# Two products per weight tile instead of three in the MLP of a 256-token block pair on one Trainium2 core

## The chip, the cores and the metric

The kernel runs on one core of one Trainium2 chip. The metric is the device time of one launch in microseconds; the runs shown are three, and a profiled execution stands beside them.

## The reference, cut to what matters

Two transformer blocks follow each other on 256 tokens of width 2048, in float32. The first is a gated convolution with attention, the second an attention with adaptive modulation, pooling and an MLP. The change is in the MLP of the second block alone:

```
def squared_relu_mlp(h, w_up, w_down):
    return jnp.square(jax.nn.relu(h @ w_up)) @ w_down

hm = modulate(rms_norm_2(x, norm_mlp_w[layer]), sh_m, sc_m)
x = x + g_m * squared_relu_mlp(hm, w_mlp_up[layer], w_mlp_down[layer])
...
return rms_norm_2(x, final_norm_w)
```

`w_up` is 2048 x 8192 and `w_down` 8192 x 2048.

## The kernel before, in words

**Tiles and units.** Activations lie with features on the 128 partitions and the 256 tokens along the free axis (P = 128, T = 256, KT = 16 feature tiles). A unit is one output tile of 128 features: 16 weight tiles of 128 x 128, each multiplied with one of the 16 tiles of the activation. Its weights come from HBM in two halves of 512 KB (8 weight tiles each) into a ring of four slots (`raw`), so the ring holds two units.

**Three products.** Float32 values are split in two parts of type fp32r, a high one and a low one. ScalarE copies a half from `raw` to `hi` (line 700), VectorE subtracts to get `lo` (line 1016). An activation tile holds its high part in columns 0 to 255 and its low part in columns 256 to 511 of `actA` or `actB`. For each weight tile TensorE makes three products of 256 columns into the first half of one bank of PSUM, G[0] or G[1] by turns: hi times high (line 388), lo times high (389), hi times low (390). `half_unit` (376) waits for the lo part of its half, and its first half for the bank's evacuation two units back; the 24th product of each half counts `w_used`.

**The MLP.** It has 4 groups. A group is 16 up units (2048 hidden features, from `actA` into `actB`), then 16 down units (from `actB`, added up in `acc`, in the last group put with the gate into `resid`). TensorE's order is that of the units (lines 668 to 679); the first down unit waits product by product for the tiles of `actB`. So there are 128 units with 16 weight tiles each, 2048 weight tiles.

**ScalarE** runs through one iteration for each unit (969 to 987). In an up unit u: copy the first half of unit u+2 to `hi` (once unit u has used that slot), wait for the tile of `actB` of unit u-1, wait for unit u's last product, evacuate the bank with Relu to `t4` (711, counts `evac_done`), square `t4` into the high part of `actB` (977), copy the second half of unit u+2 to `hi`. In a down unit only the two copies to `hi` are there, and in the last group a square for the final norm (858).

**VectorE** runs through one iteration for each unit too (1408 to 1446). In an up unit u: subtract for the first half of unit u+2, wait for `evac_done`, multiply `t4` by itself (1415), subtract for the second half of unit u+2 (it waits for ScalarE's second copy), subtract to get the low part of the tile of `actB` (`low`, 1028, counts `inB`). In a down unit u: subtract for the first half, add the bank to `acc` (1423) or the last group's two operations (1425, 1426), subtract for the second half. All engines work strictly in the order of their code, and each `own` or `seq` waits for the engine's own last result.

**SyncE** loads half n of the weights as soon as the low part of half n-4 is done (line 253). Iterations of the loops are counted by the table LAPS; a wait in a loop computes its value in registers first.

Of the kernel before, what the change touches and what calls it, by code (L numbers as in the profile page):

```python
# [7 lines left out]
ALU = mybir.AluOpType  # L8
ACT = mybir.ActivationFunctionType
# [5 lines left out]
P = 128  # L15
T = 256
# [19 lines left out]
RING = 4  # L36
# [5 lines left out]
for _name, _n in (("gain1", 16), ("conv_w", 24), ("conv_gain", 8), ("attn_gain", 8), ("q_gain", 1), ("k_gain", 1),  # L42
# [17 lines left out]
    "act w_out": {"nt": 4, "nt_hi": 4, "sqs": 4, "sq_ready": 4, "hi_done": 8, "chunk": 1, "ada_copied": 1},  # L60
    "act q": {"p_turned": 4, "p_copied": 4, "chunk": 1, "ada_copied": 1, "hi_done": 4, "values": 2, "nt_hi": 2, "tile": 2, "es_ready": 2, "probs_ready": 8},
    "act w_out_2": {"sqs": 4, "sq_ready": 4, "hi_done": 8},
    "act up": {"nt_hi": 2, "hi_done": 4},
    "act down": {"hi_done": 4},
    "act last down": {"hi_done": 4, "sqs": 2, "sq_ready": 2},
    "dve heads": {"head": 1, "seq": 4, "negmax_ready": 1, "lo_done": 8, "probs_scaled": 1, "sum": 2, "sum_taken": 2, "ms_ready": 1, "norm": 1, "diag_ready": 1, "qk_ready": 1, "z": 1, "chunk": 1, "ada_added": 1},
# [1 line left out]
    "dve w_out": {"seq": 4, "nt_ready": 4, "lo_done": 8, "nt": 4, "inC": 4, "sqs": 4, "sq_added": 4, "chunk": 1, "ada_added": 1},  # L68
    "dve q": {"p_turned": 4, "p_copied2": 4, "rot": 2, "seq": 14, "rope_done": 2, "qr_ready": 2, "nt": 2, "inB": 2, "scores": 8, "negmax_ready": 2, "lo_done": 4, "tile": 2, "probs_scaled": 8, "chunk": 1, "ada_added": 1},
    "dve w_out_2": {"lo_done": 8, "sqs": 4, "sq_added": 4},  # L70
    "dve up": {"seq": 2, "lo_done": 4, "nt": 2, "inB": 2},
    "dve down": {"lo_done": 4},
    "dve last down": {"seq": 2, "lo_done": 4, "sqs": 2, "sq_added": 2},
}


# [35 lines left out]
def program(nc, t_in, out):  # L112
    with ExitStack() as ctx:
# [3 lines left out]
        def sem(name):  # L117
            return ctx.enter_context(nc.semaphore(name))
# [116 lines left out]
        rot_ready, rope_done = sem("rot_ready"), sem("rope_done")  # L235
        pooled_ready, pool_ready = sem("pooled_ready"), sem("pool_ready")
        sink_ready, acc_zero = sem("sink_ready"), sem("acc_zero")
        out_ready, out_sent = sem("out_ready"), sem("out_sent")
        dve_seq, act_seq = sem("dve_seq"), sem("act_seq")

# [132 lines left out]
        def _(pe):  # L373
            turn = Turns()

            def half_unit(at, j, half, x, ready=None, ready_base=0):
                slot = (2 * j + half) % RING
                pe.wait_ge(lo_done, at.unit(j, 1 + half, 2))
                if half == 0 and not (isinstance(at.i, int) and at.base + j < 2):
                    pe.wait_ge(evac_done, at.unit(j, -1))  # L380
                bank = G[j % 2][:, 0:T]
                for n in range(KT // 2):
                    k = half * KT // 2 + n
                    if ready is not None:
                        pe.wait_ge(ready, ready_base + k + 1)
                    cols = slice(n * P, (n + 1) * P)

                    pe.matmul(bank, hi[:, slot, cols], x[:, k, 0:T], start=(k == 0), stop=False, skip_group_check=True)  # L388
                    pe.matmul(bank, lo[:, slot, cols], x[:, k, 0:T], start=False, stop=False, skip_group_check=True)  # L389
                    m = pe.matmul(bank, hi[:, slot, cols], x[:, k, T:2 * T], start=False, stop=(k == KT - 1),  # L390
                                  skip_group_check=True)
                m.then_inc(w_used, 1)

            def unit(at, j, x, ready=None, ready_base=0, ada=None):
                half_unit(at, j, 0, x, ready, ready_base)
                if ada is not None:
                    ada_rows(ada)
                half_unit(at, j, 1, x, ready, ready_base)

            def ada_rows(q):  # L400

# [266 lines left out]
            def pair_units(laps, base, x, ready=None, ready_base=0):  # L668
                with turn.lap(pe, laps, "pe mlp") as i:
                    for j in range(2):  # L670
                        unit(At(base, 2, i), j, x, ready, ready_base)


            for g in range(MLP_GROUPS):
                base = U_MLP + 2 * KT * g
                pair_units(8, base, actA, inA if g == 0 else None, 2 * KT)
                unit(At(base + KT), 0, actB, inB, KT * (2 + g))
                unit(At(base + KT), 1, actB)
                pair_units(7, base + KT + 2, actB)
            total_sums(3)  # L680
            broadcast()
# [3 lines left out]
        def _(act):  # L685
            turn = Turns()

            def own(event):

                act.wait_ge(event, turn.next(event.name))  # L690
# [15 lines left out]
            def evacuate(at, j, dst, func=ACT.Copy):  # L706

                act.wait_ge(w_used, at.unit(j, 2, 2))
                if not (isinstance(at.i, int) and at.base + j < 1):
                    act.wait_ge(evac_done, at.unit(j))  # L710
                act.activation(dst, G[j % 2][:, 0:T], func).then_inc(evac_done, 1)  # L711
                evacuated(at, j)
# [256 lines left out]
            for g in range(MLP_GROUPS):  # L969
                base = U_MLP + 2 * KT * g  # L970
                with turn.lap(act, 8, "act up") as i:
                    for j in range(2):
                        at = At(base, 2, i)
                        split(at, j, 0)
                        act.wait_ge(inB, i * 2 + (KT * (2 + g) + j - 1))
                        evacuate(at, j, t4[:, j], ACT.Relu)
                        act.activation(actB[:, bass.ds(i * 2 + j, 1), 0:T], t4[:, j:j + 1], ACT.Square).then_inc(nt_hi, 1)
                        own(nt_hi)
                        split(at, j)
                last = g == MLP_GROUPS - 1  # L980
                with turn.lap(act, 7 if last else 8, "act last down" if last else "act down") as i:
                    for j in range(2):
                        at = At(base + KT, 2, i)
                        split(at, j, 0)
                        split(at, j)
                        if last:
                            square(at, j, (sq[:, j:j + 1], resid[:, bass.ds(i * 2 + j, 1)]))
# [5 lines left out]
        def _(dve):  # L993
# [3 lines left out]
            def own(event):  # L997

                dve.wait_ge(event, turn.next(event.name))
# [4 lines left out]
            def seq(ins):  # L1004

                ins.then_inc(dve_seq, 1)
                dve.wait_ge(dve_seq, turn.next("seq"))

            def tt(dst, a, b, op):
                return dve.tensor_tensor(dst, a, b, op)  # L1010

            def split(at, j, half=1):

                slot = (2 * j + half) % RING
                dve.wait_ge(hi_done, at.unit(j, 5 + half, 2))
                tt(lo[:, slot], raw[:, slot], hi[:, slot], ALU.subtract).then_inc(lo_done, 1)
                own(lo_done)

            def summed(at, j):

                dve.wait_ge(w_used, at.unit(j, 2, 2))
                dve.wait_ge(evac_done, at.unit(j))
                return G[j % 2][:, 0:T].rearrange("p (a t) -> p a t", a=1)

            def evacuated(at, j):
                dve.wait_ge(evac_done, at.unit(j, 1))
# [381 lines left out]
            for g in range(MLP_GROUPS):  # L1408
                base = U_MLP + 2 * KT * g
                with turn.lap(dve, 8, "dve up") as i:  # L1410
                    for j in range(2):
                        at, u = At(base, 2, i), bass.ds(i * 2 + j, 1)
                        split(at, j, 0)
                        evacuated(at, j)
                        seq(tt(t4[:, 2 + j], t4[:, j], t4[:, j], ALU.mult))
                        split(at, j)
                        low(actB[:, u, 0:T], actB[:, u, T:2 * T], t4[:, 2 + j:3 + j], inB)

                def down(at, j, u, splits, gate):
                    if splits:  # L1420
                        split(at, j, 0)
                    if gate is None:
                        tt(acc[:, u], acc[:, u], summed(at, j), ALU.add).then_inc(evac_done, 1)
                    else:
                        seq(tt(t4[:, 2 + j:3 + j], acc[:, u], summed(at, j), ALU.add))
                        dve.scalar_tensor_tensor(resid[:, u], t4[:, 2 + j:3 + j], gate, resid[:, u], ALU.mult,
                                                 ALU.add).then_inc(evac_done, 1)
                    if splits:
                        split(at, j)
                    if gate is not None:  # L1430
                        add_squares(j)

                if g == 0:
                    dve.wait_ge(acc_zero, 1)
                if g < MLP_GROUPS - 1:
                    with turn.lap(dve, 8, "dve down") as i:
                        for j in range(2):
                            down(At(base + KT, 2, i), j, bass.ds(i * 2 + j, 1), True, None)
                else:
                    with turn.lap(dve, 7, "dve last down") as i:  # L1440
                        for j in range(2):
                            down(At(base + KT, 2, i), j, bass.ds(i * 2 + j, 1), True,
                                 adav[:, 0, bass.ds(i * 2 + G_M + j, 1)])
                    for j in range(2):
                        k = KT - 2 + j
                        down(At(UNITS - 2), j, slice(k, k + 1), False, adav[:, 0, G_M + k:G_M + k + 1])
# [111 lines left out]
```

## Time and profile before

| | |
|---|---|
| three runs | 1846.96, 1847.7, 1849.94 us, median 1847.7 us |
| the profiled execution, its own time | 1844.44 us |
| its span | 1842.8 us |
| mean granted TensorE clock | 0.968 |
| busy: PE, DVE, ACT | 1701.0 us (92%), 1028.3 us (56%), 769.5 us (42%) |
| DMA, mean | 203 GB/s |

The span is the time from the first to the last instruction that was recorded; the execution's own time has 1.6 us more around it. PE's busy time counts overlapping products once and says nothing of how close the array is to its peak.

### The profile page before, as it was taken

Reading aid. Unit: us, or ns where it says so; the run is one execution under the profiler, and the core shown is the slowest. Engines: PE = TensorE matmul, PEld = TensorE weight load, DVE = VectorE, ACT = ScalarE, POOL = GpSimd, SP = SyncE. Lnnn points to the kernel's source line nnn. Section 1 sums busy time; section 2 is a strip of 40 time slices with the busy share of each in tenths; the row PEclk is TensorE's granted clock in tenths of the full one; section 3 lists DMA queues with packets and bytes.
Section 4 is the critical chain, followed back from the end, with each engine's and each line's share of the span. In section 5 each row is a group of like instructions: output and inputs, shape, how many; then the busy total and the mean of one; then the engine's idle time right before and its main releaser. Section 6 shows DMA issues by size and latency. Waiting matters only on the chain.

```text
span 1842.8 us, 38184 instructions
## 1 busy us (share of the span) xinstructions
PE 1701.0 (92%) x13630; PEld 1582.0 (86%) x13630; DVE 1028.3 (56%) x1539; ACT 769.5 (42%) x1086; POOL 31.4 (2%) x48
## 2 busy tenths in 40 slices
PE   3899999899989997988889859999999999999996
PEld 3788888788877877866779859999999999999996
DVE  5445454455556557556665575545554555455565
ACT  5344444334333334444434435434543454345442
POOL 0000000000000000000000000000000000000000
PEclk9899999899998999999999969999999999999998
DMA  7677777588775774654235515555555555555552
GB/s 307 244 267 249 263 262 256 205 290 299 282 275 192 284 279 148 216 193 179 81 116 171 178 62 182 182 182 182 182 183 182 182 183 183 182 182 182 183 182 91
DMA packets 88336, 374.19 MB, mean 203 GB/s; under 512 B 10256, under 2 KB 10768, under 8 KB 75488
## 3 DMA queue, kind: packets, MB, share of 16 engines
q1 hardware_dynamic: 87120, 369.54, 58.0%
q0 software_dynamic: 1168, 4.00, 0.7%
q8 instruction: 31, 0.51, 0.1%
q14 instruction: 17, 0.14, 0.0%
HBM read 371.40 MB, written 2.10 MB: 203 GB/s over the span
## 4 chain that ended last, share of the span: by engine, by line
issue 74%; PE 11%; DVE 11%; ACT 4%; DVEq 1%; POOL 0%; ACTq 0%; DMA 0%; POOLq 0%
DVE lo L1010 3%; PE G L388 3%; PE G L389 2%; PE G L390 2%; ACT hi L693 2%; PE M L594 1%; DVE sm L1291 1%; DVE blk L1304 1%; DVE blk L1010 1%; ACT blk L929 1%; DVE blk L1312 1%; PE S L568 1%; PE S L647 1%; ACT sq L858 0%; DVE t L1057 0%
## 5 line engine op out<-in xcount | busy, mean ns | idle before, releaser
L1010 DVE TENSOR_TENSOR lo<-raw,hi 128x1024 fp32r<-128x1024 f32 x496 | 607.7, 1225 | 439.3 <-ACT hi L693 403.1
L388 PE MATMUL G<-actA,hi 128*128 128x256 f32 x2368 | 690.7, 292 | 32.5 <-DVE actA L1010 31.9
L693 ACT ACTIVATE hi<-raw 128x1024 fp32r<-128x1024 f32 x496 | 525.2, 1059 | 399.5 <-PE G L390 381.0
L389 PE MATMUL G<-actA,lo 128*128 128x256 f32 x2368 | 675.9, 285 | 0.0
L390 PE MATMUL G<-actA,hi 128*128 128x256 f32 x2368 | 675.5, 285 | 0.0
L388 PEld LDWEIGHTS G<-actA,hi 128*128 128x128 f32 x2368 | 459.7, 194 | 91.5 <-issue 73.3
L389 PEld LDWEIGHTS G<-actA,lo 128*128 128x128 f32 x2368 | 460.4, 194 | 0.3
L390 PEld LDWEIGHTS G<-actA,hi 128*128 128x128 f32 x2368 | 459.9, 194 | 0.0
L388 PE MATMUL G<-actB,hi 128*128 128x256 f32 x1536 | 440.8, 287 | 3.0 <-DVE actB L1010 3.0
L389 PE MATMUL G<-actB,lo 128*128 128x256 f32 x1536 | 437.6, 285 | 0.0
L390 PE MATMUL G<-actB,hi 128*128 128x256 f32 x1536 | 437.2, 285 | 0.0
L388 PEld LDWEIGHTS G<-actB,hi 128*128 128x128 f32 x1536 | 297.8, 194 | 17.1 <-issue 11.7
L389 PEld LDWEIGHTS G<-actB,lo 128*128 128x128 f32 x1536 | 298.0, 194 | 0.2
L390 PEld LDWEIGHTS G<-actB,hi 128*128 128x128 f32 x1536 | 297.8, 194 | 0.0
L711 ACT ACTIVATE W<-G 128x256 f32<-128x256 f32 x80 | 30.7, 384 | 187.9 <-PE G L390 186.2
L410 PE MATMUL ADA<-ada_raw,cpad 128*32 128x512 f32 x768 | 100.9, 605 | 0.0
L711 ACT ACTIVATE t<-G 128x256 f32<-128x256 f32 x64 | 24.6, 384 | 118.5 <-PE G L390 118.5
L1010 DVE TENSOR_TENSOR t<-t 128x256 f32<-128x256 f32 x64 | 27.3, 426 | 43.5 <-ACT t L711 43.5
L1010 DVE TENSOR_TENSOR actB<-t,actB 128x256 f32 (+1 forms) x88 | 37.5, 426 | 22.9 <-DVE lo L1010 20.8
L858 ACT ACTIVATE sq<-resid 128x256 f32 (+1 forms) x48 | 20.1, 418 | 69.0 <-DVE resid L1393 48.4
L437 PE MATMUL M<-W,ones 128*128 128x256 f32 x28 | 12.2, 525 | 34.1 <-DVE W L1037 34.1
L344 POOL TENSOR_TENSOR rr<-ms,neg_half 128x4 f32<-128x4 f32 x15 | 15.2, 1013 | 1524.6 <-DVE ms L1042 1524.6
(161 smaller groups left out, 935.0 us busy)
## 6 DMA issues: line engine op xcount, KB each, us to landing
raw<-stream_dram SPq DMA_DIRECT2D x496, 512.0 KB, 3.4
ada_raw<-w_ada_dram SPq DMA_DIRECT2D x96, 1024.0 KB, 6.2
x_tok<-x_tok_dram SPq DMA_DIRECT2D x1, 2048.0 KB, 7.9
resid<-xT_dram SPq DMA_DIRECT2D x1, 2048.0 KB, 10.5
ctx_tok<-ctx_tok_dram SPq DMA_DIRECT2D x1, 2048.0 KB, 17.9
W<-ctxT_dram POOLq DMA_DIRECT2D x16, 128.0 KB, 5.7
out_dram<-resid SPq DMA_DIRECT2D x4, 512.0 KB, 2.6
ada_raw<-pool_w_dram POOLq DMA_DIRECT2D x1, 1024.0 KB, 4.9
```

The costliest lines, as they stand in the source:

```text
L388: pe.matmul(bank, hi[:, slot, cols], x[:, k, 0:T], start=(k == 0), stop=False, skip_group_check=True)
L389: pe.matmul(bank, lo[:, slot, cols], x[:, k, 0:T], start=False, stop=False, skip_group_check=True)
L390: m = pe.matmul(bank, hi[:, slot, cols], x[:, k, T:2 * T], start=False, stop=(k == KT - 1), skip_group_check=True)
L410: m = pe.matmul(ADA[32 * g:32 * g + 32, :], cpad[:, 4 * q + g, :], ada_raw[:, q % 2, g, :], start=(q == 0), stop=(q == 3), tile_position=( ...
L568: pe.matmul(bank[:, 0:T], q, kT[rows, s, :], start=True, stop=False, skip_group_check=True)
L594: m = pe.matmul(M[64 * h:64 * h + 64, 0:T], v[:, k % 2, g:g + 64], turned[:, h, k, :], start=(k == 0), stop=(k == 3), tile_position=(0, 64 ...
L647: x = pe.matmul(S[m][:, 0:T], pool_w[:, g, k, m * P:(m + 1) * P], pooled[:, k, :], start=(k == 0), stop=(k == 1), skip_group_check=True)
L693: return act.activation(dst, src, ACT.Copy)
L711: act.activation(dst, G[j % 2][:, 0:T], func).then_inc(evac_done, 1)
L858: act.activation(src[0], src[1], ACT.Square).then_inc(sq_ready, 1)
L929: act.activation(probs[:, c], S[c][:], ACT.Exp, bias=sm[:, 8 + c:9 + c], scale=HD2 ** -0.5, accum_out=sm[:, 20 + c:21 + c]).then_inc(probs ...
L1010: return dve.tensor_tensor(dst, a, b, op)
```

## The change

In the MLP, `pair_unit` takes the place of `unit`. For each weight tile it makes one product of hi with all 512 columns of the activation tile (high and low part side by side, into both halves of the bank) and one of lo with the 256 columns of the high part, into the first half. It waits once, at its start, for both low halves of the weights and for the bank. Since the result lies in two halves of a bank, they are added outside TensorE. In an up unit ScalarE copies the second half to `t4` and counts `half_out`; VectorE adds the first half, then takes max(t, 0) times t in one operation and counts `nt_ready`; ScalarE waits for that and makes the high part of `actB`; only then does it make its second copy to `hi`. In a down unit VectorE makes one more addition. The columns per weight tile stay 768.

```
-    "act up": {"nt_hi": 2, "hi_done": 4},
+    "act up": {"half_out": 2, "nt": 2, "nt_hi": 2, "hi_done": 4},
-    "dve up": {"seq": 2, "lo_done": 4, "nt": 2, "inB": 2},
-    "dve down": {"lo_done": 4},
-    "dve last down": {"seq": 2, "lo_done": 4, "sqs": 2, "sq_added": 2},
+    "dve up": {"half_out": 2, "nt_ready": 2, "lo_done": 4, "nt": 2, "inB": 2},
+    "dve down": {"seq": 2, "lo_done": 4},
+    "dve last down": {"seq": 4, "lo_done": 4, "sqs": 2, "sq_added": 2},
@@ TensorE
+            def pair_unit(at, j, x, ready=None, ready_base=0):
+                pe.wait_ge(lo_done, at.unit(j, 2, 2))
+                pe.wait_ge(evac_done, at.unit(j, -1))
+                bank = G[j % 2]
+                for k in range(KT):
+                    slot, n = (2 * j + k // 8) % RING, k % 8
+                    if ready is not None:
+                        pe.wait_ge(ready, ready_base + k + 1)
+                    cols = slice(n * P, (n + 1) * P)
+                    pe.matmul(bank[:], hi[:, slot, cols], x[:, k, :], start=(k == 0), stop=False, skip_group_check=True)
+                    m = pe.matmul(bank[:, 0:T], lo[:, slot, cols], x[:, k, 0:T], start=False, stop=(k == KT - 1),
+                                  skip_group_check=True)
+                    if n == 7:
+                        m.then_inc(w_used, 1)
@@
-                        unit(At(base, 2, i), j, x, ready, ready_base)
+                        pair_unit(At(base, 2, i), j, x, ready, ready_base)
...
-                unit(At(base + KT), 0, actB, inB, KT * (2 + g))
-                unit(At(base + KT), 1, actB)
+                pair_unit(At(base + KT), 0, actB, inB, KT * (2 + g))
+                pair_unit(At(base + KT), 1, actB)
@@ ScalarE, up unit
                         split(at, j, 0)
                         act.wait_ge(inB, i * 2 + (KT * (2 + g) + j - 1))
-                        evacuate(at, j, t4[:, j], ACT.Relu)
-                        act.activation(actB[:, bass.ds(i * 2 + j, 1), 0:T], t4[:, j:j + 1], ACT.Square).then_inc(nt_hi, 1)
-                        own(nt_hi)
+                        act.wait_ge(w_used, at.unit(j, 2, 2))
+                        copy(t4[:, j], G[j % 2][:, T:2 * T]).then_inc(half_out, 1)
+                        own(half_out)
+                        high(actB[:, bass.ds(i * 2 + j, 1), 0:T], t4[:, 2 + j:3 + j])
                         split(at, j)
@@ VectorE, up unit
                         split(at, j, 0)
+                        dve.wait_ge(half_out, turn.next("half_out"))
+                        dve.wait_ge(evac_done, at.unit(j))
+                        tt(t4[:, j], t4[:, j], G[j % 2][:, 0:T], ALU.add).then_inc(evac_done, 1)
                         evacuated(at, j)
-                        seq(tt(t4[:, 2 + j], t4[:, j], t4[:, j], ALU.mult))
+                        dve.scalar_tensor_tensor(t4[:, 2 + j], t4[:, j], 0.0, t4[:, j], ALU.max, ALU.mult).then_inc(nt_ready, 1)
+                        own(nt_ready)
                         split(at, j)
                         low(actB[:, u, 0:T], actB[:, u, T:2 * T], t4[:, 2 + j:3 + j], inB)
@@ VectorE, down unit
+                    second = G[j % 2][:, T:2 * T].rearrange("p (a t) -> p a t", a=1)
                     if gate is None:
-                        tt(acc[:, u], acc[:, u], summed(at, j), ALU.add).then_inc(evac_done, 1)
+                        seq(tt(acc[:, u], acc[:, u], summed(at, j), ALU.add))
+                        tt(acc[:, u], acc[:, u], second, ALU.add).then_inc(evac_done, 1)
                     else:
-                        seq(tt(t4[:, 2 + j:3 + j], acc[:, u], summed(at, j), ALU.add))
+                        seq(tt(t4[:, j:j + 1], acc[:, u], summed(at, j), ALU.add))
+                        seq(tt(t4[:, 2 + j:3 + j], t4[:, j:j + 1], second, ALU.add))
                         dve.scalar_tensor_tensor(resid[:, u], t4[:, 2 + j:3 + j], gate, resid[:, u], ALU.mult,
                                                  ALU.add).then_inc(evac_done, 1)
```

## Rows read from the trace of the kernel before

**Rows 1.** The page: busy time by engine, and the clock in 40 slices of the span.

```profile
PE 1701.0 (92%) x13630; PEld 1582.0 (86%) x13630; DVE 1028.3 (56%) x1539; ACT 769.5 (42%) x1086; POOL 31.4 (2%) x48
...
PEclk9899999899998999999999969999999999999998
```

**Rows 2.** Windows; stretch and length, PE, PEld, DVE, ACT, POOL busy (instructions), clock, DMA.

```profile
1360.00:1400.00 40.00, 40.00 (x336) 40.00 (x335) 20.96 (x23) 16.35 (x17) 0.00 (x0) 1.00 0.57 185
```

**Rows 3.** Timeline of ScalarE in down units: start, duration, instruction, idle time before it.

```profile
1381.80 1.06 ACT L693 ACTIVATE hi<-raw 128x1024 fp32r<-128x1024 f32 x1 [1.82 <-PE G L390]
1384.68 1.06 ACT L693 ACTIVATE hi<-raw 128x1024 fp32r<-128x1024 f32 x1 [1.82 <-PE G L390]
```

**Rows 4.** Timeline of TensorE in an up unit, two products that follow each other.

```profile
1300.00 0.28 PE L389 MATMUL G<-actA,lo 128*128 128x256 f32 x1
1300.12 0.28 PE L390 MATMUL G<-actA,hi 128*128 128x256 f32 x1
```

**Rows 5.** Timeline of TensorE: a plain float32 product of 256 columns, in two passes.

```profile
738.35 0.31 PEld L537 LDWEIGHTS M<-W,blk 128*128 128x128 f32 x2
738.46 0.59 PE L537 MATMUL M<-W,blk 128*128 128x256 f32 x2
```

**Rows 6.** Timeline of TensorE's weight loads, the first two of a half unit.

```profile
87.17 0.19 PEld L388 LDWEIGHTS G<-actA,hi 128*128 128x128 f32 x1
...
87.28 0.19 PEld L389 LDWEIGHTS G<-actA,lo 128*128 128x128 f32 x1
```

**Rows 7.** Timeline of TensorE where the granted clock is the lower one.

```profile
965.18 0.38 PE L389 MATMUL G<-actB,lo 128*128 128x256 f32 x1
...
965.39 0.28 PE L390 MATMUL G<-actB,hi 128*128 128x256 f32 x1
```

**Rows 8.** Timeline of ScalarE and VectorE in one up unit, the rows of TensorE left out.

```profile
1301.23 0.39 ACT L711 ACTIVATE t<-G 128x256 f32<-128x256 f32 x1 [1.90 <-PE G L390]
...
1301.75 0.42 ACT L977 ACTIVATE actB<-t 128x256 f32 x1
1302.20 1.06 ACT L693 ACTIVATE hi<-raw 128x1024 fp32r<-128x1024 f32 x1
1303.30 1.23 DVE L1010 TENSOR_TENSOR lo<-raw,hi 128x1024 fp32r<-128x1024 f32 x1 [1.22 <-ACT hi L693]
1304.04 1.06 ACT L693 ACTIVATE hi<-raw 128x1024 fp32r<-128x1024 f32 x1 [0.77 <-PE G L390]
1304.79 0.43 DVE L1010 TENSOR_TENSOR actB<-t,actB 128x256 f32 x1 [0.27 <-DVE lo L1010]
1305.34 1.23 DVE L1010 TENSOR_TENSOR lo<-raw,hi 128x1024 fp32r<-128x1024 f32 x1
```

**Rows 9.** Timeline of VectorE in an up unit after which the loop turns.

```profile
1483.35 0.43 DVE L1010 TENSOR_TENSOR actB<-t,actB 128x256 f32 x1 [0.34 <-DVE lo L1010]
1484.19 1.23 DVE L1010 TENSOR_TENSOR lo<-raw,hi 128x1024 fp32r<-128x1024 f32 x1 [0.41 <-DVE actB L1010]
```

**Rows 10.** Timeline of VectorE in a down unit of the last group.

```profile
1745.48 0.48 DVE L1426 SCALAR_TENSOR_TENSOR resid<-t,adav,resid 128x256 f32 x1 [0.16 <-DVE t L1010]
```

**Rows 11.** Timeline of VectorE (three rows) and ScalarE (the last) in the norm.

```profile
1085.63 0.48 DVE L1057 SCALAR_TENSOR_TENSOR t<-resid,scale_m,M 128x256 f32<-128x256 f32 x1
1086.14 0.35 DVE L1063 TENSOR_SCALAR t<-t,adav 128x256 f32<-128x256 f32 x1
...
1087.05 0.35 DVE L1063 TENSOR_SCALAR t<-t,adav 128x256 f32<-128x256 f32 x1
...
1087.50 0.42 ACT L693 ACTIVATE actA<-t 128x256 fp32r<-128x256 f32 x1 [0.49 <-DVE t L1063]
```

**Rows 12.** Groups of instructions from 1000 us on: the additions of the down units.

```profile
L1010 DVE TENSOR_TENSOR acc<-acc,G 128x256 f32 x48 | 20.2, 421 | 36.0 <-PE G L390 36.0
```

**Rows 13.** The page: costliest groups, the first product of each weight tile from actB.

```profile
L388 PE MATMUL G<-actB,hi 128*128 128x256 f32 x1536 | 440.8, 287 | 3.0 <-DVE actB L1010 3.0
```

**Rows 14.** Windows: a stretch with waits in the second block's attention, same columns as rows 2.

```profile
780.00:820.00 40.00, 32.98 (x270) 24.02 (x264) 25.48 (x53) 16.08 (x32) 0.00 (x0) 1.00 0.49 181
```

More of the change, by code:

```diff
@@ L237, in program @@
         sink_ready, acc_zero = sem("sink_ready"), sem("acc_zero")
+        half_out = sem("half_out")
         out_ready, out_sent = sem("out_ready"), sem("out_sent")
```

## The prediction, made before the run

> **What bounds the kernel now.** I read the page first: TensorE is busy 92% of the span and the granted clock is near full nearly everywhere [rows 1]. That says which engine, not why. The windows of the MLP say that nothing interrupts it: PE busy 40.00 of 40 us, clock 1.00, while VectorE works 21 us and ScalarE 16 us of the 40 [rows 2]. In the down units ScalarE begins a copy each 2.88 us, always released by the last product of a half unit [rows 3]; so a half unit of 24 products takes 2.88 us, a unit 5.76 us, a product 0.120 us, which is what the products show side by side [rows 4]. The 128 units of the MLP cost 128 x 5.76 = 737 us, all TensorE's. Today ScalarE and VectorE only follow: they wait in every unit [rows 8].
>
> **What TensorE gains.** One product in three goes away, its columns don't. 256 columns at 2.4 GHz are 0.107 us, so 0.013 us of each 0.120 is something else. No fp32r product of 512 columns is in the trace, so I bound the pair (512 + 256 columns). Upper bound, no gain: if the 0.120 grows with the columns, the pair takes 0.240 + 0.120 = 0.360. For this speaks that loads of weights can follow each other in 0.11 [rows 6], so that loading alone isn't what makes 0.120; and at the lower clock products follow in 0.21, which is 256 columns at 1.2 GHz and nothing more [rows 7]. Lower bound: a plain float32 pass, whose 256 columns take 0.213 (half rate), is followed by the next one after 0.59 - 0.38 = 0.21, with nothing on top [rows 5]. If the load is what a 256-column product waits for, a 512-column one hides it: 0.216 + 0.120 = 0.336. These rows pull to either end, and neither shows full-rate streaming of 512 columns; I take the middle, where each product costs its columns and 0.013: 0.227 + 0.120 = 0.347, a unit 16 x 0.347 = 5.55 us. TensorE then needs 128 x 0.21 = 27 us less (between 0 and 49 us).
>
> The Trainium skill, "TensorE: Matmul & The Clock Gate", Back-to-back issue gap, puts a lone product at its columns plus 2.5 ns, 109 ns for 256. The trace disagrees for this stream, 0.120 [rows 4]. By that rule a pair would be an estimated 0.325 us and a unit 5.2 us.
>
> **What VectorE and ScalarE lose: a loop that is longer than a unit.** In an up unit of today, evacuation, square and the second copy to hi run on ScalarE without asking VectorE. After the change ScalarE waits, ahead of its second copy, for VectorE's result; and VectorE's second subtraction waits for that copy. Both queues are strictly ordered by the code, so VectorE's iteration is one chain whatever TensorE does:
> - subtract, first half: 1.23 [rows 8];
> - step to the addition when all is there: 0.12 to 0.34 between such instructions [rows 8, 9], taken 0.20;
> - addition from the bank: 0.42, as acc's [rows 12];
> - step on its own result: 0.03 to 0.16 [rows 10, 11], taken 0.05 (no loop address);
> - max and multiply: 0.48 [rows 10, 11];
> - VectorE to ScalarE: 1087.40 to 1087.50, 0.10 [rows 11], with an address 0.14;
> - ScalarE's high copy 0.42 [rows 11], then 0.03, its copy to hi 1.06, and 0.04 to VectorE [rows 8];
> - subtract, second half: 1.23;
> - step 0.27 or 0.34, taken 0.30; the low part 0.43; step 0.12 or, where the loop turns, 0.41, taken 0.27 [rows 8, 9].
>
> The sum is 6.30 us (6.15 to 6.5 with the steps' ends). It is above 5.76 and above every bound of TensorE's unit. VectorE stands idle 1.69 us in the middle of it. So TensorE, which now wants both halves ahead of a unit, waits for the second subtraction. I replayed the four queues unit by unit with these durations. A group's first three up units still pass at TensorE's pace, since VectorE enters without arrears; the other 13 take 6.30: 13 x (6.30 - 5.55) = 9.8 us. Then the first down unit waits at its last product for tile 15 of actB: that low part comes one loop and 0.73 us after the subtraction that let this unit start, 7.0 us, where the product is due after 5.2: 1.8 us. Waits of this kind are 3.0 us in the whole kernel today [rows 13]. Four groups: 4 x 11.6 = 46 us.
>
> **The rest.** Down units: VectorE's two subtractions 2.46, two additions 0.84 and steps make about 3.9 us of 5.55, and ScalarE's second copy waits for nobody but TensorE; the second addition (0.42 and a step) costs nothing while this cover stands, 64 x 0.5 us without it. The last unit has no cover: one addition and its step, +0.5 us. The single wait for weights costs nothing in down units, for the second subtraction ends about 2.5 us after the unit before the last has ended; uncovered, it is the loop above. DMA: the same bytes; SyncE's loads wait for subtractions that come later by at most the same loop, and a slot is refilled a whole unit ahead. No DMA, GpSimd or SyncE instruction is moved. LAPS costs nothing, it only counts.
>
> **Sum.** -27 + 46 + 0.5 = +20 us. From the profiled execution's own 1844.4 us that is 1864; this execution lies 3.3 us below the median of the runs, and for a median run the number is 1847.7 + 20 = 1868 us.
>
> **The rivals.**
> - Columns set the pace: the pair stays at 0.360. Nothing is saved, the loop costs 13 x 0.54 + 1.3 = 8.3 us a group: +33, 1881 us. For it rows 6 and 7, against it rows 5.
> - The load sets the pace: pair 0.336, unit 5.37. -49 in TensorE, and 14 x 0.93 + 1.5 = 14.5 us a group back: +9, 1857 us. Here the gain is nearly all eaten by the loop.
> - Full speed, not slower: TensorE sheds the 0.013 of both products, as the plain passes do [rows 5], a unit is 5.2 us. -72, and 4 x 17.3 back: -3 with the loop as counted, 1845 us. Each 0.1 us that the loop is shorter than 6.30 is worth 6 us more, so it decides to the fast side from a loop below about 6.25; against it the steady 0.120 of rows 4. The rule of the Trainium skill quoted above ends here as well.
> - The loop doesn't bind: if ScalarE's second copy somehow came free of VectorE's result, only the 27 us are left, 1821 us. The order of the code speaks against it.
> - The clock drops: TensorE waits 0.75 us in each 6.3. At 1.2 GHz a unit would take over 10 us, some 64 x 4 = 250 us more. Against it: a stretch with PE busy only 33 of 40 us kept clock 1.00 [rows 14].
>
> **How the numbers follow.** Forecast (loop of 6.2 to 6.4, pair near 0.347) 0.34; columns 0.26; load 0.18; full speed 0.10; loop doesn't bind 0.04; clock 0.02; loop above 6.5, +35 or more, 0.06. The range takes the forecast with its loop bounds and the two ends of the pair: 1850 (load, loop 6.2) to 1886 (columns, loop 6.4); left out are full speed, the free loop, the clock and the long loop, about 2 in 10. A change of this kernel can be told from none above about 0.2%, 3.7 us. Faster takes the free loop, most of full speed with a shorter loop, and a little of load: 0.12. Same: the rest of full speed and a little of load, 0.08. Slower: 0.80.
>
> **What would show it.** In the up windows TensorE is no longer at 40.00 of 40; the timeline has VectorE's second subtraction at 6.3 us steps, with about 1.7 us idle ahead of it released by ScalarE's copy to hi, and the first product of an up unit waits for that subtraction. In the down windows TensorE is full and ScalarE's copies stand 5.55 us apart in pairs (5.76: columns; 5.37: load; 5.2: full speed). The first down unit of a group waits some 1.8 us for actB. The clock stays 1.00. I am wrong if up units take under 6.0 us, or if TensorE waits for something else than VectorE's subtraction.

## The result, and the profile after

| | before | after |
|---|---|---|
| median of the runs | 1847.33 us (4 runs) | 1864.95 us (4 runs, 1860.93 to 1866.07) |
| ratio | | 1.0098, 95% interval 1.0084 to 1.0113 |
| the profiled execution, its own time | 1844.44 us | 1864.4 us |
| its span | 1842.8 us | 1862.7 us |
| busy: PE, DVE, ACT | 1701.0, 1028.3, 769.5 us | 1696.8, 1081.5, 770.0 us |
| first product of the MLP | 1073.4 us | 1077.5 us |
| last product of the MLP | 1825.0 us | 1844.5 us |
| from there to the end of the span | 17.79 us | 18.25 us |

The change makes the kernel 17.6 us slower, 1.0%; 20 were forecast. Of the 20.0 us between the two spans (before rounding) 4.0 lie ahead of the MLP, where nothing was changed: in the profiles of this case the MLP's first product starts anywhere from 1071.8 to 1078.5 us. The last three lines of the table set that aside. They are read from TensorE's records, and the length of the MLP (first to last product) is used for all profiles below: 751.5 us before, 767.0 us after, +15.5; and +0.46 after it.

An up window of the kernel before, then an up window and a down window after the change (columns as in [rows 2], whose window of before lies in up units only up to 1364.3 us):

```profile
1320.00:1360.00 40.00, 40.00 (x336) 40.00 (x334) 23.13 (x28) 20.06 (x29) 0.00 (x0) 1.00 0.54 181
```

```profile
1320.00:1360.00 40.00, 37.67 (x206) 31.25 (x206) 24.29 (x33) 18.67 (x26) 0.00 (x0) 1.00 0.48 164
...
1400.00:1440.00 40.00, 40.00 (x233) 34.94 (x231) 23.53 (x30) 15.23 (x15) 0.00 (x0) 1.00 0.57 187
```

Against before, TensorE has gaps where up units run and none where down units run; the granted clock is 1.00 in all three. What ends the gaps is in the changed kernel's waits from 1120 us on (engine and line that waited, what it waited for: total us, times, longest):

```profile
ACT hi L709 <- PE G L411: 193.5, 122, 1.8
DVE lo L1027 <- ACT hi L709: 179.1, 120, 1.7
ACT actB L709 <- DVE t L1435: 157.8, 60, 2.9
...
PE G L410 <- DVE lo L1027: 16.7, 42, 0.7
```

The last row is TensorE's wait for the second low half; the third is new too: ScalarE stands 2.6 us in each up unit ahead of its high copy, waiting for VectorE. No wait for a DMA is among them. VectorE in two up units (line 1027 is every tensor operation, 1435 the maximum and multiply):

```profile
1519.31 1.23 DVE L1027 TENSOR_TENSOR lo<-raw,hi 128x1024 fp32r<-128x1024 f32 x1 [1.69 <-ACT hi L709]
1520.88 0.43 DVE L1027 TENSOR_TENSOR actB<-t,actB 128x256 f32 x1 [0.34 <-DVE lo L1027]
1521.71 1.23 DVE L1027 TENSOR_TENSOR lo<-raw,hi 128x1024 fp32r<-128x1024 f32 x1 [0.41 <-DVE actB L1027]
1523.16 0.42 DVE L1027 TENSOR_TENSOR t<-t,G 128x256 f32<-128x256 f32 x1 [0.23 <-DVE lo L1027]
1523.62 0.42 DVE L1435 SCALAR_TENSOR_TENSOR t<-t 128x256 f32<-128x256 f32 x1
1525.71 1.23 DVE L1027 TENSOR_TENSOR lo<-raw,hi 128x1024 fp32r<-128x1024 f32 x1 [1.67 <-ACT hi L709]
...
1531.74 1.22 DVE L1027 TENSOR_TENSOR lo<-raw,hi 128x1024 fp32r<-128x1024 f32 x1 [1.69 <-ACT hi L709]
```

The chain can be followed row by row: the short idle times in brackets (0.34, 0.41, 0.23) are the steps, and ahead of each second subtraction VectorE idles 1.67 to 1.69 us. The second subtractions start 6.40 and 6.03 us apart, 6.21 in the mean. ScalarE's half of it, between 1523.62 and 1525.71 (two copies to hi stand in one row here, 1.06 us each):

```profile
1524.17 0.42 ACT L709 ACTIVATE actB<-t 128x256 f32 x1 [2.74 <-DVE t L1435]
1524.62 2.23 ACT L709 ACTIVATE hi<-raw 128x1024 fp32r<-128x1024 f32 x2
```

And TensorE at the start of the next up unit, then in a down unit:

```profile
1526.29 0.28 PE L411 MATMUL G<-actA,lo 128*128 128x256 f32 x1
1527.07 0.49 PE L410 MATMUL G<-actA,hi 128*128 128x512 f32 x1 [0.50 <-DVE lo L1027]
```

```profile
1399.90 0.40 PE L410 MATMUL G<-actB,hi 128*128 128x512 f32 x1
1400.13 0.28 PE L411 MATMUL G<-actB,lo 128*128 128x256 f32 x1
1400.25 0.39 PE L410 MATMUL G<-actB,hi 128*128 128x512 f32 x1
```

The subtraction that began at 1525.71 ends at 1526.94, and the unit's first product follows at 1527.07. In a down unit the wide product is followed after 0.23, the narrow after 0.12: a pair in 0.35, where three products took 0.36.

TensorE's time from unit to unit, from the starts of the units' first products in its records:

```
group        up units 4 to 16       first down    other down units
before       5.76                   5.76          5.76
after, 1     5.55, 5.90, 6.34 ...   7.16          5.65
after, 2     5.78, 6.02, 6.41 ...   7.25          5.55
after, 3     5.97, 6.03, 6.41 ...   7.24          5.55
after, 4     6.10, 6.02, 6.51 ...   7.25          5.65
```

The dots stand for units that go on in the same alternation. In groups 2 to 4 the three up units ahead of these take 5.55 to 5.66.

### The profile page after: what moved, and what is told of

Same layout as the page of the kernel before. It is cut to its first block, busy times and chain, and to the rows that moved or that the text cites. A ratio compares the mean times of both kernels' runs of the same rounds, so it can differ in the third digit from the quotient of the medians.

```text
span 1862.7 us, 34258 instructions
## 1 busy us (share of the span) xinstructions
PE 1696.8 (91%) x11582; PEld 1466.5 (79%) x11582; DVE 1081.5 (58%) x1667; ACT 770.0 (41%) x1086; POOL 31.4 (2%) x48
## 4 chain that ended last, share of the span: by engine, by line
issue 74%; DVE 11%; PE 10%; ACT 4%; DVEq 1%; DMA 1%; POOL 0%; ACTq 0%; POOLq 0%; SPq 0%
DVE lo L1027 4%; PE G L389 2%; PE G L391 2%; PE G L390 2%; ACT hi L709 2%; PE M L610 1%; DVE sm L1308 1%; DVE blk L1321 1%; DVE blk L1027 1%; ACT blk L945 1%; PE S L584 1%; DVE blk L1329 1%; PE S L663 1%; DVE sqsum L1027 0%; ACT sq L874 0%
## 5 line engine op out<-in xcount | busy, mean ns | idle before, releaser
L389 PE MATMUL G<-actA,hi 128*128 128x256 f32 x1344 | 397.2, 296 | 20.5 <-DVE actA L1027 19.9
L410 PE MATMUL G<-actA,hi 128*128 128x512 f32 x1024 | 369.8, 404 | 28.1 <-DVE lo L1027 14.8
L391 PE MATMUL G<-actA,hi 128*128 128x256 f32 x1344 | 382.5, 285 | 0.0
L410 PE MATMUL G<-actB,hi 128*128 128x512 f32 x1024 | 359.7, 397 | 6.8 <-DVE actB L1027 4.9
L389 PEld LDWEIGHTS G<-actA,hi 128*128 128x128 f32 x1344 | 259.7, 193 | 78.4 <-issue 65.1
L410 PEld LDWEIGHTS G<-actA,hi 128*128 128x128 f32 x1024 | 194.1, 190 | 89.0 <-issue 35.2
L390 PEld LDWEIGHTS G<-actA,lo 128*128 128x128 f32 x1344 | 260.3, 194 | 0.3
L391 PEld LDWEIGHTS G<-actA,hi 128*128 128x128 f32 x1344 | 259.9, 193 | 0.0
L410 PEld LDWEIGHTS G<-actB,hi 128*128 128x128 f32 x1024 | 192.2, 188 | 55.4 <-DVE actB L1027 6.2
L411 PEld LDWEIGHTS G<-actA,lo 128*128 128x128 f32 x1024 | 195.2, 191 | 0.0
L411 PEld LDWEIGHTS G<-actB,lo 128*128 128x128 f32 x1024 | 192.9, 188 | 0.0
L389 PE MATMUL G<-actB,hi 128*128 128x256 f32 x512 | 151.5, 296 | 3.3 <-DVE actB L1027 3.3
L391 PE MATMUL G<-actB,hi 128*128 128x256 f32 x512 | 148.0, 289 | 0.0
L709 ACT ACTIVATE actB<-t 128x256 f32 (+1 forms) x88 | 36.8, 418 | 199.9 <-DVE t L1435 164.2
L389 PEld LDWEIGHTS G<-actB,hi 128*128 128x128 f32 x512 | 101.0, 197 | 17.7 <-issue 10.9
```

The costliest lines, as they stand in the source:

```text
L410: pe.matmul(bank[:], hi[:, slot, cols], x[:, k, :], start=(k == 0), stop=False, skip_group_check=True)
L411: m = pe.matmul(bank[:, 0:T], lo[:, slot, cols], x[:, k, 0:T], start=False, stop=(k == KT - 1), skip_group_check=True)
L709: return act.activation(dst, src, ACT.Copy)
```

## The experiments

Each ran on one chip beside runs of the kernel before, whose median was 1846.29 us beside the first four, 1844.93 beside the second four, 1844.45 beside the last three.

**e1_reorder: the loop cut by exchanging two lines of ScalarE.**

```
                         own(half_out)
-                        high(actB[:, bass.ds(i * 2 + j, 1), 0:T], t4[:, 2 + j:3 + j])
                         split(at, j)
+                        high(actB[:, bass.ds(i * 2 + j, 1), 0:T], t4[:, 2 + j:3 + j])
```

> The changed kernel, but in an up unit ScalarE makes its second copy to hi ahead of the wait for VectorE's result, then the high copy. Theory (VectorE's loop through ScalarE sets the pace of the up units): the loop is cut; VectorE's iteration is its own work and steps, about 4.6 us, below TensorE's 5.55 to 5.65, so up units take 5.55 to 5.65 as the down units do, the wait in the first down unit goes, and the time is 27 us less than before, 1821 us (1817 to 1826). Rival (TensorE's single wait for both halves of the weights makes the loss): that wait is kept, so up units stay near 6.2 and the time stays at 1865. Rival (VectorE simply has too much work): the work is the same, so the time stays at 1865.

Measured: 1830.85 us, ratio 0.9912 (0.9892 to 0.9933), and MLP 737.5 us. Both rivals fall: the single wait and VectorE's work are all still there, and 34 us of the changed kernel's median are gone, 29.5 of them seen in the MLP of the profiled execution (the slowest of the four, 1835.84 us). The up window shows TensorE without a gap, beside a VectorE that is busier than in the changed kernel:

```profile
1320.00:1360.00 40.00, 40.00 (x228) 34.64 (x227) 26.35 (x36) 20.72 (x30) 0.00 (x0) 1.00 0.56 188
```

But 1831 is above the expected range. In this profile all units took 5.65, none 5.55; ScalarE's evacuations are 5.65 apart:

```profile
1505.19 0.39 ACT L709 ACTIVATE t<-G 128x256 f32<-128x256 f32 x1 [1.77 <-PE G L411]
...
1510.84 0.39 ACT L709 ACTIVATE t<-G 128x256 f32<-128x256 f32 x1 [1.77 <-PE G L411]
```

The last three experiments ask why.

**e2_half_waits: the single wait undone.**

```
-                pe.wait_ge(lo_done, at.unit(j, 2, 2))
+                pe.wait_ge(lo_done, at.unit(j, 1, 2))
...
+                    if k == KT // 2:
+                        pe.wait_ge(lo_done, at.unit(j, 2, 2))
```

> The changed kernel, but TensorE waits for the low part of the first half at its start and for that of the second half at its ninth weight tile. Theory (loop): VectorE's iteration isn't touched; TensorE starts some units earlier and then waits in the middle or, in the first down unit, for the last tile of actB; the time stays within 3 us of 1865. Rival (the single wait makes the loss): up units fall to 5.55 to 5.65 and the time to about 1821.

Measured: 1866.96 us, MLP 772.2 us, 5 us longer than with the single wait. More up units pass early (eight of a group at 5.55 in groups 2 to 4), then they take 6.2 as well, and the first down unit of a group takes 10.6 to 10.9 us: it waits for tiles of actB that VectorE's loop delivers no sooner. Over the four groups up units 4 to 16 take 13.0 us less than in the changed kernel and the first down units 14.3 more. So the wait of TensorE only chooses where the loss is seen.

The 5 us come from somewhere else, the clock. TensorE stands idle for 3.95 us ahead of the last weight tile of the first down unit, and comes out of this wait at the lower clock; the granted clock of the second down unit is 0.81 in group 1. The window is that unit, the rows are two wide products in it:

```profile
1191.50:1198.20 6.70, 6.70 (x33) 5.82 (x33) 3.96 (x5) 2.12 (x2) 0.00 (x0) 0.81 0.64 220
```

```profile
1191.50 0.63 PE L412 MATMUL G<-actB,hi 128*128 128x512 f32 x1
...
1192.14 0.63 PE L412 MATMUL G<-actB,hi 128*128 128x512 f32 x1
```

A pair takes 0.64 us here, 768 columns at 1.2 GHz. The second down units take 6.58 to 7.62 us, 5.8 us in all above the units after them. In the changed kernel TensorE's wait in the first down unit is short enough (1.23 us idle in group 2) that the clock of these units stays 1.00.

**e3_three_products: only TensorE's gain undone.**

```
-                    pe.matmul(bank[:], hi[:, slot, cols], x[:, k, :], start=(k == 0), stop=False, skip_group_check=True)
-                    m = pe.matmul(bank[:, 0:T], lo[:, slot, cols], x[:, k, 0:T], start=False, stop=(k == KT - 1),
+                    pe.matmul(bank[:, 0:T], hi[:, slot, cols], x[:, k, 0:T], start=(k == 0), stop=False, skip_group_check=True)
+                    pe.matmul(bank[:, 0:T], lo[:, slot, cols], x[:, k, 0:T], start=False, stop=False, skip_group_check=True)
+                    m = pe.matmul(bank[:, T:2 * T], hi[:, slot, cols], x[:, k, T:2 * T], start=False, stop=(k == KT - 1),
                                   skip_group_check=True)
```

> The changed kernel with three products of 256 columns for each weight tile again (hi times high and lo times high into the first half of the bank, hi times low into the second). Theory (loop sets the up units, TensorE only the down units): up units stay at 6.2 but for the first ones of a group, down units go back to 5.76; against the changed kernel 60 x 0.16 for the down units and 12 x 0.2 for the first up units, less 4 x 0.2 in the first down unit: +11 us, 1876. Rival (TensorE's pace sets all units): 128 x 0.16 to 0.2, +20 to +26 us, 1885 or more.

Measured: 1870.52 us; MLP 777.7 us, 10.7 above the changed kernel's, as the theory has it. The median is only 5.6 above the changed kernel's, where 11 were expected; between the two profiled executions it is 5.1, because the part ahead of the MLP is 5.6 us shorter in this one. The up units keep their 6.0 and 6.4 with three products, since the loop doesn't ask TensorE:

```profile
1334.85 1.23 DVE L1028 TENSOR_TENSOR lo<-raw,hi 128x1024 fp32r<-128x1024 f32 x1 [1.67 <-ACT hi L710]
...
1340.87 1.23 DVE L1028 TENSOR_TENSOR lo<-raw,hi 128x1024 fp32r<-128x1024 f32 x1 [1.69 <-ACT hi L710]
```

**e4_down_only: the change in the down units alone.** `unit`, Relu and square of the kernel before in the up units, `pair_unit` and the second addition in the down units:

```
-                pair_units(8, base, actA, inA if g == 0 else None, 2 * KT)
+                pair_units(8, base, actA, inA if g == 0 else None, 2 * KT, one=unit)
```

> The kernel before with the change in the down units alone; the up units have their three products, Relu and square on ScalarE as before. Theory: up units 5.76, down units 5.55 to 5.65 with the second addition hidden, the last unit 0.5 us longer: 64 x 0.11 to 0.21 less, 7 to 13 us below before, 1834 to 1840. Rival (the second addition or the single wait costs something where VectorE follows TensorE): at or above before, 1847 or more.

Measured: 1836.26 us, ratio 0.9947 (0.9929 to 0.9965); MLP 740.8 us, 10.7 less than before. The second addition is free but for the last unit (18.24 us follow the MLP, as in the changed kernel), and this half of the change is a gain. Up units took 5.76; the down units 5.65 in groups 1 and 3, 5.55 in groups 2 and 4.

**e5_before_once: the single wait in the kernel before.**

```
-                pe.wait_ge(lo_done, at.unit(j, 1 + half, 2))
+                if once:
+                    if half == 0:
+                        pe.wait_ge(lo_done, at.unit(j, 2, 2))
+                else:
+                    pe.wait_ge(lo_done, at.unit(j, 1 + half, 2))
```

> The kernel before with one edit: in the MLP TensorE waits for both low halves of a unit's weights at its start, as the change does, with the three products as before. Theory: the second subtraction ends some 3.5 us after the unit before the last has ended, and TensorE needs it 5.76 us after, so the single wait costs nothing: 1846.3 within 2 us, units of 5.76 throughout. Rival (the single wait takes room that is needed): up units above 5.76, 64 x 0.1 us or more, above 1853.

Measured: 1845.11 us, ratio 1.0005 (0.9995 to 1.0015), MLP 751.0 us. The single wait costs nothing while the copies don't wait for VectorE.

**e6_reorder_three: e1_reorder with the three products of e3_three_products.**

> The kernel of e1_reorder (ScalarE's second copy to hi ahead of its wait for VectorE's result) with three products of 256 columns for each weight tile. Theory: the new evacuation is wholly beside TensorE once the loop is cut, so units take 5.76 everywhere and the time is that of before plus the last unit's 0.5 us: 1845 to 1849; all that e1_reorder gained came from the products. Rival (the evacuation through two engines itself saved or cost something): more than 3 us off before.

Measured: 1849.2 us, ratio 1.0019 (1.0003 to 1.0036). The MLP took 751.6 us and what follows it 18.24, against 751.5 and 17.79 before, in favour of the theory; the total is 4 us above before, outside the 3 that were allowed, and the interval reaches down to 0.6 us. The profiled parts leave no place for more than 0.5 us, but the profiled execution is the fastest of the six (1845.08 us); the rest isn't settled.

**e7_extra_op: the loop made longer.**

```
                         evacuated(at, j)
+                        dve.tensor_tensor(sqsum2[:], t4[:, j], t4[:, j], ALU.add)
                         dve.scalar_tensor_tensor(t4[:, 2 + j], t4[:, j], 0.0, t4[:, j], ALU.max, ALU.mult).then_inc(nt_ready, 1)
```

> The changed kernel with one more addition of 128x256 on VectorE in each up unit, between the addition of the bank's halves and the maximum, its result unused. Theory (loop): the loop grows by 0.42 and a step of 0.03, 6.21 to 6.66; 13 to 14 units of each group and 0.4 us in the first down unit: +25 us on the changed kernel, 1890. Rival (TensorE or the copies, not VectorE, set the up units): VectorE has 1.6 us idle in each unit, which takes it: 1865.

Measured: 1885.51 us, MLP 788.2 us, 21.2 longer than the changed kernel's. VectorE's idle time doesn't take the operation: it still stands 1.69 us ahead of its second subtraction, so it is the chain and not its load. The size is 21 instead of 25, because the two operations that don't depend on each other start 0.34 apart and overlap, and the loop grows by 0.34 and not by 0.45:

```profile
1324.47 0.42 DVE L1436 TENSOR_TENSOR sqsum<-t 128x256 f32<-128x256 f32 x1
1324.81 0.42 DVE L1437 SCALAR_TENSOR_TENSOR t<-t 128x256 f32<-128x256 f32 x1
1326.91 1.22 DVE L1028 TENSOR_TENSOR lo<-raw,hi 128x1024 fp32r<-128x1024 f32 x1 [1.69 <-ACT hi L710]
```

**e8_wide_lo: the price of a product.**

```
-                    m = pe.matmul(bank[:, 0:T], lo[:, slot, cols], x[:, k, 0:T], start=False, stop=(k == KT - 1),
+                    m = pe.matmul(bank[:], lo[:, slot, cols], x[:, k, :], start=False, stop=(k == KT - 1),
```

> The kernel of e1_reorder with the lo product over all 512 columns too (it adds the product of the two low parts, which the other kernels leave out): two products of 512 for each weight tile and nothing else changed. If a product costs its columns at about 0.45 ns each (0.2315 for 512, 0.115 for 256, as the changed kernel's products show), a pair takes 0.463 to 0.470, a unit 7.4 to 7.5, the time 2052 to 2070. If each product costs its columns at 2.4 GHz and a fixed 0.013 (the prediction's split): 0.453, 7.25, 2036. If a 512-column product hides the load behind it: 0.432, 6.9, 1990.

Measured: 2035.98 us, every unit 7.25 us, every product 0.2267 us after the one before:

```profile
1400.04 0.39 PE L410 MATMUL G<-actA,hi 128*128 128x512 f32 x1
1400.27 0.39 PE L411 MATMUL G<-actA,lo 128*128 128x512 f32 x1
1400.49 0.39 PE L410 MATMUL G<-actA,hi 128*128 128x512 f32 x1
```

512 columns at 2.4 GHz are 0.2133, so 0.0133 is left, the same as in 0.1200 with 256 columns. The price is fixed per product: it doesn't grow with the columns, and a wide product doesn't hide it. Each product here has a weight load of its own; which of the two makes the 0.0133 isn't shown.

**e9_pairs_grouped, e10_halves_grouped, e11_reorder_again: 5.55 or 5.65.** The first two put the wide products of two, or of eight, weight tiles ahead of the narrow ones (the core of the edit, GRP being 2 or 8); the third is e1_reorder's kernel once more.

```
+                for first in range(0, KT, GRP):
...
+                    for k in range(first, first + GRP):
...
+                        pe.matmul(bank[:], hi[:, slot, cols], x[:, k, :], start=(k == 0), stop=False, skip_group_check=True)
+                    for k in range(first, first + GRP):
...
+                        m = pe.matmul(bank[:, 0:T], lo[:, slot, cols], x[:, k, 0:T], start=False, stop=(k == KT - 1),
```

> The kernel of e1_reorder with the products of two weight tiles put together: hi of tile k, hi of tile k+1 (512 columns each), then lo of k, lo of k+1 (256 each). The same products and sums. e1_reorder's units took 5.65 where 2 x 0.0133 on top of the columns gives 5.55, and its products 0.2366 + 0.1168 where e8_wide_lo's took 0.2267 each. If the change between a wide and a narrow product makes the extra 0.007 of a pair, there are half as many changes: units of 5.55 to 5.60, time 1818 to 1826. If the extra belongs to the number of columns or products, it stays: 5.65, 1831.

> As e9_pairs_grouped with the eight products of hi of a half unit first, then its eight of lo. Two changes of width in a unit in place of 31. If the change of width costs: units of 5.55, time about 1820; the first down unit of a group wants tile 15 of actB 0.8 us earlier in the unit, which may cost up to 0.5 us a group. Rival: as above, 5.65 and 1831.

> The kernel of e1_reorder once more, beside the two above on one chip, since its four times lay 7 us apart. If the two unit times seen in the changed kernel's groups (5.55 and 5.65) are picked anew in each execution, the times spread between 1821 and 1834 and a profile shows either; if they belong to the code, units are 5.65 again and the median is 1831.

Measured: e9 1819.23 us (1818.98 to 1819.9), units of 5.57; e10 1824.5 us (1822.7 to 1827.1), units of 5.59; e11 1818.89 us (1816.99 to 1822.62), ratio 0.9854 (0.9832 to 0.9876), all units 5.55, MLP 724.0 us. So the same kernel ran at 5.65 on the first occasion and at 5.55 on this, on another chip:

```profile
1503.26 0.39 ACT L709 ACTIVATE t<-G 128x256 f32<-128x256 f32 x1 [1.71 <-PE G L411]
...
1508.80 0.39 ACT L709 ACTIVATE t<-G 128x256 f32<-128x256 f32 x1 [1.71 <-PE G L411]
```

It isn't bound to the code, nor to a chip alone, since one execution of the changed kernel and one of e4_down_only show both, in different groups. Nor was it drawn anew in each execution, as the expectation had it: the four times of e11 lie within 5.6 us, those of e1 within 6.6, and the two paces are 13.6 us apart over 128 units. Grouping gives neither value exactly and gains nothing over the faster one. The unit of e9 and its time came out where they were expected if the change of width makes the extra, but that cause isn't shown, since e11 has all 31 changes of a unit at 5.55; and e10, with the fewest changes, was 4.5 us slower than expected.

## Why the prediction was right

It named 1868 us, 1850 to 1886, and slower at 0.80. By its own steps:

- **The bound before, and what TensorE gains.** Pair 0.347, unit 5.55: the down units of groups 2 and 3 have it exactly, e11_reorder_again everywhere. It was the middle between rows that pulled to either end, a choice that came out and not a figure that a row had shown. The split (columns and 0.0133 for each product) stands in streams of one width (e8_wide_lo, [rows 4]). In the alternating stream only the sum does: in the profile of e11 the wide product is followed after 0.230 and the narrow after 0.117. The rivals "columns" (5.76), "load" (5.37) and "full speed" (5.2) are out. The Trainium skill, "TensorE: Matmul & The Clock Gate", Back-to-back issue gap, puts a lone product 2.5 ns above its columns; the traces disagree for these streams of fp32r products, where it is 13.3 ns at 256 columns [rows 4] and at 512 (e8_wide_lo). The plain passes of [rows 5] start 0.215 to 0.219 us apart in the records, so "nothing on top" was read 2 ns or more too low; only the lower bound of the pair leans on it.
- **The loop.** Right in its place, its idle time (1.69 forecast, 1.67 and 1.69 measured) and its effect (e1_reorder, e7_extra_op). The sum was 0.09 too long, 6.30 for 6.21: 0.06 of it in the maximum and multiply, costed at 0.48 by rows of the same instruction with a vector as its scalar [rows 10, 11], which took 0.42 with a constant. Over 52 up units this is 4.7 us. Another 1.6 us fell away because the loop doesn't bind fully from unit 4 on: units 4 and 5 of group 1 and unit 4 of the others take less than 6.21.
- **Room at a group's start and wait at its end.** Three units at TensorE's pace: measured three in groups 2 to 4, one more in group 1. First down unit 1.8 longer: 7.25 for 5.55, 1.7. The wait is seen where it was put, at the last weight tile:

```profile
1381.99 0.28 PE L411 MATMUL G<-actB,lo 128*128 128x256 f32 x1
1383.50 0.50 PE L410 MATMUL G<-actB,hi 128*128 128x512 f32 x1 [1.23 <-DVE actB L1027]
```

- **The rest.** The additions of the down units hidden (e4_down_only), the single wait free without the loop (e5_before_once) and no cause with it (e2_half_waits), the last unit +0.5 (0.46), the clock 1.00 in the windows with gaps in each up unit.
- **The step that missed** is small: in the down units of groups 1 and 4 a pair took 0.353 and not 0.347. The prediction knew one pace of TensorE where the runs have two; this cost 30 down units and the first three up units of group 2 0.1 us each, 3.5 us.

**The sum as measured**, on the MLP's length: the products gain 751.5 - 724.0 = 27.5 us (27 were forecast). The changed kernel lies 767.0 - 724.0 = 43 us above e11_reorder_again; 3.5 of it are the slower pace, so the loop and the first down units cost 39.5 us (46). With the last unit's 0.5 this makes +16, and +20 was named: a loop counted 6.5 us too dear and a slower pace of 3.5 us that wasn't foreseen in part cancel. That the two profiled spans differ by just 20 us is luck, since 4 of it lie ahead of the MLP.

## What to carry to other kernels

When an operation is taken off the busiest engine and its remainder goes to two helpers that must now answer each other, add up the chain through both queues in the order of the code, with the steps between instructions, and compare it with one period of the busy engine: here VectorE was busy 61% and ScalarE 47% of an up window and yet they set the pace. Look then for work in the waiting queue that doesn't need the answer, and put it ahead of the wait: exchanging two lines turned 1.0% slower into 0.9% faster than before in one measurement (1830.85 us beside 1846.29) and 1.5% in another (1818.89 beside 1844.45). Where a wait can't be removed, look at its length too: the short waits of each up unit left TensorE's clock at 1.00, the one of 3.95 us in e2_half_waits didn't. Where a stage's gain and loss hide each other, undo one part at a time and compare the stage's own length rather than the total, which here moved by up to 7 us ahead of the stage.

## What the runs showed of the hardware

- An fp32r product with its own weight load costs its columns at 2.4 GHz and 13.3 ns, at 256 columns (0.1200) and at 512 (0.2267), one following another of its width. Fewer and wider products save that, 27 us over 2048 weight tiles here.
- A stream that alternates the two widths runs at one of two paces, 0.347 or 0.353 a pair. In the profiles of the changed kernel and of e4_down_only all units of a group's down phase had one pace, and it changed between groups; in those of e1 and e11, without waits between the groups, one pace held for the whole MLP. What picks it is open.
- Two operations of VectorE of 0.42 us that don't depend on each other start 0.34 us apart (e7_extra_op).
- After TensorE had stood idle for 3.95 us its pairs took 0.64 us, the pace of 1.2 GHz, and the granted clock of the next unit was 0.81; after 1.23 us idle it stayed 1.00 (e2_half_waits, the changed kernel).
